# Weight sums of a feed-forward in four slots, longer VectorE instructions, and a quarter's products in the order gate, sums, up

**Trace summary.** The page is one execution under the profiler, slowest core; times in us unless marked ns, Lnnn a source line. Parts: engine busy times, 40 slices in busy tenths (PEclk is TensorE's granted clock), DMA queues, the critical chain, the costliest instruction groups (busy, mean ns, idle before and its releaser), DMA issues.

```text
span 2803.9 us, 34346 instructions
## 1 busy us (share of the span) xinstructions
PE 2789.1 (99%) x13154; PEld 2329.8 (83%) x13154; DVE 2219.1 (79%) x2554; ACT 1485.1 (53%) x1747; POOL 14.5 (1%) x20
## 2 busy tenths in 40 slices
PE   9999999999999999999999999999999999999998
PEld 8888888888898888888888888888888888888887
DVE  6869757865565888889888877687799888889885
ACT  5544545554544555555455555755655555555564
POOL 0000000000000000000000000000000000000000
PEclk9999999999999999999999999999999999999999
DMA  7546355555545555655655558543665656565654
GB/s 250 202 155 199 112 182 190 186 189 180 165 150 197 196 193 197 206 199 199 202 196 194 196 165 270 177 160 125 204 200 189 203 187 208 197 204 198 204 187 158
DMA packets 276010, 530.71 MB, mean 189 GB/s; under 512 B 8769, under 2 KB 32465, under 8 KB 275393
## 3 DMA queue, kind: packets, MB, share of 16 engines
q1 hardware_dynamic: 274864, 527.01, 56.6%
q0 software_dynamic: 752, 2.04, 0.2%
q10 hardware_dynamic: 288, 0.20, 0.0%
HBM read 527.12 MB, written 2.10 MB: 189 GB/s over the span
## 4 chain that ended last, share of the span: by engine, by line
PE 97%; DVE 1%; DMA 0%; ACT 0%; issue 0%; SPq 0%; DVEq 0%; ACTq 0%
PE ps L817 19%; PE ps L818 19%; PE ps L820 17%; PE ps L1373 10%; PE ps L1375 9%; PE ps L1374 9%; PE ps L826 2%; PE ps L902 1%; PE ps L901 1%; PE ps L900 1%; PE ps L845 1%; PE ps L846 1%; PE ps L850 1%; PE ps L1081 1%; PE ps L1367 1%; PE ps L1061 1%
## 5 line engine op out<-in xcount | busy, mean ns | idle before, releaser
L2450 DVE TENSOR_TENSOR w_lo<-raw,w_hi 128x2048 fp32r<-128x2048 f32 (+4 forms) x301 | 663.0, 2206 | 193.9 <-ACT w_hi L1683 193.1
L1683 ACT ACTIVATE w_hi<-raw 128x2048 fp32r<-128x2048 f32 (+4 forms) x301 | 555.1, 1849 | 259.5 <-DMA raw<-in_ff_w_down 107.4
L817 PE MATMUL ps<-w_hi,x_hi 128*128 128x512 f32 (+4 forms) x1760 | 679.1, 386 | 1.7 <-ACT z L1716 0.7
L818 PE MATMUL ps<-w_lo,x_hi 128*128 128x512 f32 (+4 forms) x1760 | 669.5, 380 | 0.0
L820 PE MATMUL ps<-w_hi,x_lo 128*128 128x512 f32 (+4 forms) x1536 | 582.7, 379 | 0.0
L817 PEld LDWEIGHTS ps<-w_hi,x_hi 128*128 128x128 f32 x1760 | 330.7, 188 | 62.6 <-issue 2.3
L818 PEld LDWEIGHTS ps<-w_lo,x_hi 128*128 128x128 f32 x1760 | 330.9, 188 | 58.6
L820 PEld LDWEIGHTS ps<-w_hi,x_lo 128*128 128x128 f32 x1536 | 288.4, 188 | 53.3
L2217 ACT ACTIVATE w_hi<-raw 128x1024 fp32r<-128x1024 f32 x156 | 164.9, 1061 | 278.4 <-DMA raw<-in_ff_w_up 144.7
L1373 PE MATMUL ps<-w_hi,x_hi 128*128 128x512 f32 x780 | 305.4, 392 | 0.1
L1375 PE MATMUL ps<-w_hi,x_lo 128*128 128x512 f32 x780 | 303.8, 389 | 0.0
(11 more groups left out here) (486 smaller groups left out, 4019.4 us busy)
## 6 DMA issues: line engine op xcount, KB each, us to landing
raw<-in_w_in SPq DMA_DIRECT2D x139, 1024.0 KB, 5.1
raw<-in_ff_w_gate SPq DMA_DIRECT2D x88, 1024.0 KB, 5.2
raw<-in_ff_w_up SPq DMA_DIRECT2D x88, 1024.0 KB, 5.3
raw<-in_ff_w_down SPq DMA_DIRECT2D x88, 1024.0 KB, 5.1
raw<-in_w_out SPq DMA_DIRECT2D x45, 1024.0 KB, 5.2
raw<-in_w_ple_gate SPq DMA_DIRECT2D x16, 1024.0 KB, 5.0
raw<-in_w_in SPq DMA_DIRECT2D x8, 696.0 KB, 4.3
raw<-in_w_in SPq DMA_DIRECT2D x8, 520.0 KB, 3.8
```

The lines of the kernel that those rows point to most:

```text
L817: nc.tensor.matmul(o, x[0][:, k0 + c, s], hi[:, c, 0:width], start=first and c == 0, stop=False)
L818: nc.tensor.matmul(o, x[0][:, k0 + c, s], lo[:, c, 0:width], start=False, stop=False)
L1683: nc.scalar.activation(landed_part(w_hi, u, j), landed_part(raw, u, j), ACT.Copy).then_inc(hi_ready, 1)
L2450: V.tensor_tensor(landed_part(w_lo, u, j), landed_part(raw, u, j), landed_part(w_hi, u, j).bitcast(F32), ALU.subtract).then_inc(parts_read ...
```

**Timings so far.**

| what | value |
|---|---|
| time, median of 3 runs | 2805.66 us (2805.01 to 2805.68) |
| span of the profiled execution, its own time | 2803.9 us |
| TensorE matmuls (PE) | 2789.1 us busy, 99% of the span, 13154 instructions |
| VectorE (DVE) | 2219.1 us busy, 79%, 2554 instructions |
| ScalarE (ACT) | 1485.1 us busy, 53%, 1747 instructions |
| chain that ended last | 97% TensorE |
| mean rate of transfers | 189 GB/s |

**Task.**

```python
def swiglu(x, w_gate, w_up, w_down):            # 2048 x 5632, 2048 x 5632, 5632 x 2048
    return (jax.nn.silu(x @ w_gate) * (x @ w_up)) @ w_down
...
u = rmsnorm_2(h, ff1_pre_g[i])
h = h + 0.5 * rmsnorm_2(swiglu(u, ff1_w_gate[i], ff1_w_up[i], ff1_w_down[i]), ff1_post_g[i])
...
```

**Change tried.** The weight sums get four slots (`ws` of four times 512 columns) in place of three: the difference of two up chunks, before written over the raw weights, has a slot of its own, and two of the sums are made by one instruction of 1024 columns. The four sums are split by one VectorE instruction in place of two. ScalarE rounds a whole gate unit and three chunks of an up unit in one instruction each, and VectorE takes the three up chunks in one. TensorE's products of a quarter are reordered: plain gate, sums, gate, up, plain up in quarters 1 and 2; plain gate, gate, sums, up, plain up in quarter 3; plain gate, plain up, up, three sums, gate, the last sum in quarter 0. The semaphores follow (`plain_gate_ready`, `sums_ready`, `sums_used`), VectorE's order of work in a quarter too, and silu is written over the gate's sums.

```diff
-        ws = z[:, 6144:7680].rearrange("p (s n) -> p s n", s=3)
-        gate_rest = z[:, 9216:10240].rearrange("p (t n) -> p t n", t=NT)
+        ws = z[:, 6144:8192].rearrange("p (s n) -> p s n", s=4)
+        gate_rest = z[:, 0:1024].rearrange("p (t n) -> p t n", t=NT)
...
-                def summed_pair(u, p, n, pairs, between=None, before_rest=None):
+                def summed_pair(u, p, i, between=None, before_rest=None):
 
                     j, k0, q = 2 * p % RAW, p * UC, SUMMED.index(p)
+                    sets = sets_of(i)
+                    pairs = summed_of(i)
+                    n = sums_before(no, i) + sets.index((p, 0))
                     gate, up = ([w[:, j + m, :].rearrange("p (k n) -> p k n", k=UC) for w in (w_hi, w_lo)] for m in (0, 1))
                     x = lambda c, tt: [t[:, k0 + c, tt * P:(tt + 1) * P] for t in (x_hi, x_lo)]
-                    xsum = lambda m: [xs_hi[q][:, m], xs_lo[:, q, m]]
                     of = lambda w, c: [t[:, c] for t in w]
-                    sums = lambda m: [t[:, m] for t in (ws_hi, ws_lo)]
+                    first, last = (p, 0) == sets[0], p == sets[-1][0]
+
+                    def xsum(m):
+                        return [xs_hi[q][:, m], xs_lo[:, q, m]]
 
                     def plain(bank, w):
                         for c in (2, 3):
                             for tt in range(NT):
-                                m = three(bank + tt, x(c, tt), of(w, c), p == 0 and c == 2,
+                                k = three(bank + tt, x(c, tt), of(w, c), p == 0 and c == 2,
                                           bank == 0 and p == 3 and c == 3)
-                        return m
-
-                    first, last = p == pairs[0], p == pairs[-1]
-                    pe.wait_ge(plain_ready, n * 2 + 1)
+                        return k
+
+                    def sums(banks):
+                        w = lambda m: [t[:, m] for t in (ws_hi, ws_lo)]
+                        for bank in banks:
+                            if bank == 4:
+                                k = three(4, xsum(0), w(0), first, last)
+                            elif bank == 5:
+                                k = three(5, xsum(1), w(2), first, last)
+                            elif bank == 7:
+                                k = three(7, xsum(2), w(1), first, last)
+                                if last:
+                                    k.then_inc(shared_done, 1)
+                            else:
+                                k = three(3, x(1, 1), w(3), False, p == 3)
+                        return k
+
+                    def gate_products():
+                        three(6, x(0, 0), of(gate, 0), first, last)
+                        return three(2, x(1, 0), of(gate, 1), False, p == 3)
+
+                    def up_product():
+                        return three(0, xsum(3), of(up, 1))
+
+                    if first and sets is SETS_FIRST:
+                        pe.wait_ge(xs_ready, (xs_before(no) + 1) * len(xs_runs))
+                    pe.wait_ge(plain_gate_ready, plains_before(no, i) + (pairs.index(p) + 1))
                     plain(2, gate)
-                    if between:
+                    if p == 0:
                         between()
-                    if p < 3:
-                        pe.wait_ge(plain_ready, n * 2 + 2)
+                        pe.wait_ge(parts_ready, u + 2)
                         plain(0, up)
-                    if first and pairs is SUMMED_FIRST:
-                        pe.wait_ge(xs_ready, (xs_before(no) + 1) * len(xs_runs))
-                    pe.wait_ge(ws_ready, n * 2 + 1)
-                    three(4, xsum(0), sums(0), first, last)
-                    three(5, xsum(1), sums(1), first, last)
-                    pe.wait_ge(ws_ready, n * 2 + 2)
-                    three(3, x(1, 1), sums(2), False, p == 3).then_inc(ws_used, 1)
+                        up_product()
+                        pe.wait_ge(sums_ready, n + 1)
+                        sums((4, 5, 3))
+                        before_rest()
+                        gate_products().then_inc(parts_used, 2)
+                        sums((7,)).then_inc(sums_used, 1)
+                        return
                     if before_rest:
                         before_rest()
-                    pe.wait_ge(parts_ready, u + 1)
-                    three(6, x(0, 0), of(gate, 0), first, last)
-                    three(2, x(1, 0), of(gate, 1), False, p == 3).then_inc(parts_used, 1)
+                    if p == 3:
+                        pe.wait_ge(parts_ready, u + 1)
+                        gate_products().then_inc(parts_used, 1)
+                    pe.wait_ge(sums_ready, n + 1)
+                    sums((4, 5, 7, 3)).then_inc(sums_used, 1)
+                    if p < 3:
+                        pe.wait_ge(parts_ready, u + 1)
+                        gate_products().then_inc(parts_used, 1)
                     pe.wait_ge(parts_ready, u + 2)
-                    m = three(7, xsum(2), of(up, 0), first, last)
...
+                    up_product()
+                    plain(0, up).then_inc(parts_used, 1)
...
-                def pair_hi(u, j, n, between=None):
...
+                def pair_hi(u, i, p, between=None):
+                    j = 2 * p % RAW
+                    n = sums_before(no, i) + sets_of(i).index((p, 0))
+                    act.wait_ge(raw_landed[j], u * 4 + (16 - 4 * j))
+                    nc.scalar.activation(w_hi[:, j], raw[:, j], ACT.Copy).then_inc(hi_ready, 1)
+                    if between:
+                        between()
+                    act.wait_ge(raw_landed[j + 1], u * 4 + (16 - 4 * j))
+                    nc.scalar.activation(ups(w_hi, j + 1), ups(raw, j + 1), ACT.Copy).then_inc(hi_ready, 1)
+                    for m, made_step in ((0, 1), (1, 3)):
+                        act.wait_ge(sums_made, n * 3 + made_step)
+                        nc.scalar.activation(ws_hi[:, 2 * m:2 * m + 2], ws[:, 2 * m:2 * m + 2],
+                                             ACT.Copy).then_inc(sums_hi_ready, 1)
...
+                    act.wait_ge(hid_ready, i + (h0 + 1))
                     act.wait_ge(parts_used, u + (2 * pairs[-1] + 1))
                     nc.scalar.activation(gate_rest[:, 0], ps[:, 6, :], ACT.Copy).then_inc(p1_copied, 1)
                     if pairs[-1] == 3:
@@ -2259,16 +2299,15 @@
                     else:
                         splits(u + 8, 0, 2)
                     act.wait_ge(gates_summed, i + (shared_before(no) + 1))
-                    act.wait_ge(hid_ready, i + (h0 + 1))
                     for tt in range(NT):
-                        k = nc.scalar.activation(silu[:, tt], gate_rest[:, tt], ACT.Silu, scale=rstd[:, tt:tt + 1])
+                        k = nc.scalar.activation(gate_rest[:, tt], gate_rest[:, tt], ACT.Silu, scale=rstd[:, tt:tt + 1])
                     k.then_inc(ff_silu, 1)
...
-                def pair_plain_lo(j, n, halves=(0, 1)):
...
+                def lo(part, j):
+                    return V.tensor_tensor(part(w_lo, j), part(raw, j), part(w_hi, j).bitcast(F32), ALU.subtract)
+
+                def chunks(c):
+                    return lambda tile, j: tile[:, j, c.start * BW:c.stop * BW]
+
+                def plain_gate_lo(u, p):
+
+                    dve.wait_ge(hi_ready, u + 1)
+                    lo(chunks(slice(2, 4)), 2 * p % RAW).then_inc(plain_gate_ready, 1)
+
+                def sums_at(i, p):
+
+                    return sums_before(no, i) + sets_of(i).index((p, 0))
+
+                def first_sums(u, i, p):
+
+                    j = 2 * p % RAW
+                    n = sums_at(i, p)
+                    dve.wait_ge(raw_landed[j], u * 4 + (16 - 4 * j))
+                    dve.wait_ge(raw_landed[j + 1], u * 4 + (16 - 4 * j))
                     if not isinstance(n, int) or n:
-                        dve.wait_ge(ws_used, n)
...
+                        dve.wait_ge(sums_used, n)
+                    V.tensor_tensor(ws[:, 0:2], raw[:, j + 1, 0:2 * BW].rearrange("p (k n) -> p k n", k=2),
+                                    raw[:, j:j + 2, 0:BW], ALU.subtract).then_inc(sums_made, 1)
+
+                def second_sum(i, p):
+
+                    dve.wait_ge(sums_made, sums_at(i, p) * 3 + 1)
+                    V.tensor_tensor(ws[:, 2], ws[:, 1], raw[:, 2 * p % RAW, 0:BW], ALU.add).then_inc(sums_made, 1)
+
+                def third_sum(i, p):
+
+                    dve.wait_ge(sums_made, sums_at(i, p) * 3 + 2)
+                    V.tensor_tensor(ws[:, 3], raw[:, 2 * p % RAW, BW:2 * BW], ws[:, 2],
+                                    ALU.subtract).then_inc(sums_made, 1)
+
+                def gate_lo(u, i, p):
+
+                    dve.wait_ge(hi_ready, u + 1)
+                    dve.wait_ge(sums_made, sums_at(i, p) * 3 + 3)
+                    lo(chunks(slice(0, 2)), 2 * p % RAW).then_inc(parts_ready, 1)
+
+                def up_lo(u, i, p):
+
```

(145 more changed lines are left out.)

38 lines of the change are left out of this document (3 added, 35 removed).

**Estimate beforehand.** TensorE was taken to bound the stretch, busy 667.93 of 670.00 us. A stall of 4.8 to 5.0 us in nine blocks of each of two feed-forwards, 18 x 4.85 = 87 us over 2805, gave 2893 us, range 2872 to 2908.

**Outcome.** New time over old: 1.032, so slower.

The changed kernel takes 2895.02 us (median of 4 runs, 2893.9 to 2896.19) against 2805.47 us: ratio 1.032, 95% interval 1.0307 to 1.0333. That is 89.5 us more.

What follows compares the result with a forecast made beforehand.

Steps and rivals of the forecast that it cites:

- The step on the first stop: Start of quarter 1: TensorE stands for two 1024-column VectorE instructions and the handover, near 2.8 us.
- The two instructions: Start of quarter 1: VectorE's double sum and plain gate split, 1024 columns each, 1.22 us each.
- The handover: Around those VectorE instructions in quarter 1: matmul outlasting the next one's start, weight load and signals, estimated at 0.4 us.
- The step on the second stop: Quarter 1, behind the plain gate products (2.7 us): VectorE still owes 4.9 us of work, so TensorE waits another 2.0 us.
- The step that nothing would come back: Whole changed stretch: only VectorE gets shorter, off the path; TensorE, busy 667.93 of 670.00 us, has almost no idle time.
- The size of the saving: VectorE: three instructions fewer a quarter, about 0.15 us each.
- just covered: Quarters 2 and 3: gate, up and plain up products behind the freeing signal, 4.8 us, just cover the stall.

**Why the prediction was right.**

**The outcome and its cause.** The forecast was 2893 us and 2895.02 were measured. The main cause is a chain on VectorE in quarter 1 of each block. It begins when TensorE's last product of quarter 0 signals that the sums' memory is free, and runs through the double sum, the plain gate split, two more sums, the gate's other split and the split of the sums. TensorE has only the 12 matmuls of the plain gate products (2.7 us) to do meanwhile. In a typical block TensorE needed 7.63 us for 13 matmul steps that take 2.95: 4.7 us lost. With the 0.1 us of a slower restart behind the wait, blocks take 68.35 us where they took 63.6. There are 18 such blocks: 86 us of the 89.5. Two first blocks lose about 1.1 us each at their first sums, and one of the 18 lost 1.5 us more because its clock fell where no wait hid it.

**Three ingredients, and how the runs parted them.** The signal moved behind the last product of quarter 0: with that product ahead of the up and gate products, 2.04 us earlier, the kernel took 2866.8 us, 28 us less. The double sum, which waits for the signal, stands ahead of the plain gate split: undoing that alone gave nothing back, 2907.72 us. The two stops became one, and 3.67 us were lost in a block in place of 4.7; but the clock then fell behind that one stop, where no wait followed, and that cost 1.2 to 2.7 us a block. The plain up products went behind the sums, which halves what TensorE has ready: with these restored in quarters 1 and 2 and the plain splits put ahead, the time was 2832.57 us, and with the early signal too, and the gate weights' slot freed ahead of the up weights', 2812.11 us. Four slots, the double sum, one split of four sums and silu in place were all still in that last kernel, so together they account for no more than 7 us, and short stops ahead of quarter 3's sums, 0.39 to 0.55 us in 20 blocks, show as much. How the rest of quarter 3's new order would do by itself was not tried.

**The step on the first stop held.** It was put at 2.8 us: two instructions and a handover. TensorE's step, from the start of its last matmul to that of the next, is 2.84 us, of which 0.23 is the normal distance, so 2.6 us are lost. Both terms were a little too large. The two instructions, put at 2.44 us, took 2.36, since the second begins before the first has ended. The handover, put at 0.4 us from the time at which the next matmul would have begun, took 0.25: VectorE begins 0.43 us after the last matmul's start, 0.2 us after that time, and TensorE 0.05 us after the second instruction's end.

**The step on the second stop held in sum, not in form.** It was put at 2.0 us of waiting: 4.9 us of VectorE's work less 2.7 us of plain gate matmuls, a difference that is 2.2 by its own terms. Measured are 2.07 us lost between the start of the plain gate products and that of the sums. But the wait was only 0.30 us in the block shown, and 0.2 to 0.4 in most; the rest of the time went into plain gate matmuls 0.43 us apart, at a granted clock of half. That fall was not foreseen. It did not move the end, as one block shows that kept its clock there: it waited 1.77 us, and its sums began 4.79 us after its plain gate products, exactly as in the others.

**The step that nothing would come back held.** TensorE was 99% busy before and its matmuls keep their number, so nothing that VectorE saved reached the time. The size of the saving was wrong: 234 instructions fewer at about 0.15 us each are 35 us, and the single durations do add up to 35.6 us less, but VectorE was busy for only 10.5 us less. Instructions that follow each other overlap. Those of 1,024 columns start 1.14 us apart and last 1.22, and two sums of 512 that do not need each other started 0.61 us apart before and lasted 0.69, so one in place of two saves 0.08 us there.

**Quarter 2 was called just covered, which was true by luck.** Its sum was that the products behind the freeing signal, 4.8 us, just cover the chain. By its own terms they and the plain gate matmuls are 7.5 us against a chain of 7.7; in one block of the changed kernel, quarter 2's split sums were ready 0.1 us before TensorE began with them. But the sum counted only the freeing signal. With quarter 1's stop removed by an earlier signal and by sums in memory of their own, the time was 2863.54 us: the stop moved to quarter 2, where the double sum waited 4.28 us for the up unit's load. In the changed kernel that load hides behind quarter 1's delay: in the same block ScalarE took it up 2.8 us before the double sum of quarter 2 began (1115.54 and 1118.31 us).

**A page that bears on it.** The Trainium skill, "VectorE: DVE Perf Modes", section "The TRN2 errata — SBUF-src ops pay a fixed extra latency per instruction", states a fixed cost per instruction, whatever its length, and gives (N + 151)/0.96 ns for a float32 operation of two tensors. The trace agrees for the duration of one instruction: 684 to 692 ns at 512 columns, 1,222 to 1,225 at 1,024 and 2,284 at 2,048. What joining two of them saves is less than that fixed cost, as the busy time above shows.

**What to carry to other kernels.**

When an engine that others wait for is full, look at what releases it and not at how much work the others are spared: follow the chain from the signal that frees a buffer to the next operand that the full engine needs, and set it against the work which that engine has ready meanwhile. Fewer, longer instructions tie together inputs that come at different times; an operand that is needed at once should be made ahead of one that must wait for a signal. A removed stop may uncover the next one, here a load, so the sum has to be done for every event that can open the chain.

**What the hardware showed beside that.**

TensorE's clock fell after short stops. In the changed kernel the granted clock went from 2.4 to 1.2 GHz (0.50 of full speed from 1110.40 to 1113.50 us) behind a step of 2.84 us between the starts of two matmuls, in 17 of 18 blocks: matmuls came 0.43 us apart for about 3 us, against 0.227 before. With steps of 2.17 us, in the kernel with the sums in memory of their own, 11 blocks kept the clock (65.7 us a block) and 7 lost it (67.2); with single steps of 1.18 to 1.35 us, with the plain up products restored, all 18 kept it (65.0). A fall costs about 1.5 us where nothing hides it. So a long stop, 3.90 us, moved by the plain gate split ahead of the double sum to a place without a following wait, made the kernel slower, 2907.72 us against 2895.02; there five of the 18 falls lasted longer and cost 2.5 to 2.7 us.

The Trainium skill, "TensorE: Matmul & The Clock Gate", section "Wait — 56ns, not 53.3ns?", gives 426.7 ns from start to start for 512 columns at the low clock and 215.7 ns at the high one. The trace agrees at the low clock, 0.43 us; at the high one these float32r matmuls, each with a weight load of its own, are 0.227 us apart, and the measurement decides.
